# Order of work after the first norm in a hybrid decoder layer: gate projection, norm scale in halves, value tiles

**Profiler page.** One profiled execution on the slowest core, in us unless ns is written; L12 is line 12 of the kernel. 1 busy time (PEld: TensorE's weight loads), 2 busy tenths in 40 slices (PEclk: granted clock), 3 DMA queues, 4 the chain that ended last, 5 costly groups with the idle time before them and its releaser, 6 DMA issues.

```text
span 1283.8 us, 14243 instructions; the slowest of 8 cores (1274.5 to 1283.8 us)
## 1 busy us (share of the span) xinstructions
PE 1243.6 (97%) x5709; PEld 1031.6 (80%) x5709; DVE 716.2 (56%) x781; ACT 474.7 (37%) x620; POOL 457.0 (36%) x290
## 2 busy tenths in 40 slices
PE   6999999999999999999998999999999999999995
PEld 5888888888888888888877888988888788778884
DVE  4744454536354544545457329971145646689877
ACT  4524232332323232423234233610034344548763
POOL 4446272635445454637254443401131312100001
PEclk9999999999999999999998888889999999999998
DMA  8412021211111211112040031114044655598994
GB/s 247 151 63 69 30 82 31 69 50 50 50 50 50 65 37 64 50 50 82 17 120 28 1 102 51 33 34 151 23 149 143 195 173 171 180 336 288 345 311 146
DMA packets 32213, 139.11 MB, mean 108 GB/s; under 512 B 4102, under 2 KB 4486, under 8 KB 24980
## 3 DMA queue, kind: packets, MB, share of 16 engines
q1 hardware_dynamic: 30836, 133.39, 32.4%
q10 hardware_dynamic: 1312, 4.81, 1.1%
HBM read 137.61 MB, written 0.52 MB: 108 GB/s over the span
## 4 chain that ended last, share of the span: by engine, by line
PE 89%; DVE 5%; POOL 1%; ACT 1%; issue 1%; DMA 1%; DVEq 0%; ACTq 0%
PE banks L388 14%; PE banks L390 14%; PE banks L389 14%; PE banks L889 10%; PE banks L891 10%; PE banks L890 10%; PE banks L382 6%; PE banks L384 3%; PE banks L1448 2%; POOL segments L225 1%; PE banks L1501 1%; PE banks L1456 1%; PE banks L1677 1%; PE banks L1636 1%; PE banks L1095 1%
## 5 line engine op out<-in xcount | busy, mean ns | idle before, releaser
L964 DVE SCALAR_TENSOR_TENSOR x_and_later<-banks,x_and_later 128x512 f32<-128x512 f32 x176 | 121.4, 690 | 96.4 <-PE banks L390 96.2
L225 POOL TENSOR_TENSOR segments<-raw,segments 128x1024 fp32r<-128x1024 f32 x32 | 83.8, 2629 | 237.1 <-ACT segments L220 237.1
L573 POOL TENSOR_TENSOR segments<-sums,segments 128x512 fp32r<-128x512 f32 x80 | 111.4, 1398 | 111.6 <-ACT segments L566 111.6
L388 PE MATMUL banks<-mixer_parts 128*128 128x512 f32 x352 | 137.0, 389 | 0.9 <-issue 0.9
L390 PE MATMUL banks<-mixer_parts 128*128 128x512 f32 x352 | 136.9, 389 | 0.0
L389 PE MATMUL banks<-mixer_parts 128*128 128x512 f32 x352 | 136.9, 389 | 0.0
L889 PE MATMUL banks<-x_transposed,segments 128*128 128x512 f32 x320 | 124.5, 389 | 0.0
L890 PE MATMUL banks<-x_transposed,segments 128*128 128x512 f32 x320 | 124.5, 389 | 0.0
L891 PE MATMUL banks<-x_transposed,segments 128*128 128x512 f32 x320 | 124.5, 389 | 0.0
L220 ACT CAST segments<-raw 128x1024 fp32r<-128x1024 f32 x57 | 59.2, 1048 | 146.9 <-DMA raw<-in_w_split 98.5
L586 POOL TENSOR_TENSOR mixer_parts<-mixer,mixer_parts 128x1024 fp32r<-128x1024 f32 x22 | 52.8, 2398 | 169.9 <-ACT mixer_parts L582 169.9
(11 more groups left out here) (263 smaller groups left out, 2632.2 us busy)
## 6 DMA issues: line engine op xcount, KB each, us to landing
mixer<-in_w_own SPq DMA_DIRECT2D x36, 1024.0 KB, 12.1
raw<-in_w_split SPq DMA_DIRECT2D x57, 512.0 KB, 4.1
raw<-in_w_ffn SPq DMA_DIRECT2D x40, 512.0 KB, 4.2
own_weights<-in_w_own SPq DMA_DIRECT2D x12, 1024.0 KB, 12.3
mixer<-in_w_ffn SPq DMA_DIRECT2D x22, 512.0 KB, 4.6
raw<-in_w_own SPq DMA_DIRECT2D x6, 1024.0 KB, 12.8
x_and_later<-in_x_nat ACTq DMA_DIRECT2D x2, 2048.0 KB, 7.7
x_and_later<-in_x_t SPq DMA_DIRECT2D x7, 512.0 KB, 14.1
```

Of the source, the lines that this page charges most:

```text
L225: nc.gpsimd.tensor_tensor(lo, raw[n % 2], hi, ALU.subtract).then_inc(w_split, 1)
L388: nc.tensor.matmul(ps, lh, rh, start=start, stop=False)
L573: nc.gpsimd.tensor_tensor(lo, src, hi, ALU.subtract).then_inc(sem("f_split"), 1)
L964: nc.vector.scalar_tensor_tensor(out=xs, in0=down_ps(o), scalar=0.5 / ALPHA, in1=xs, op0=ALU.mult, op1=ALU.add).then_inc(sem("f_down_evac" ...
```

**Old kernel.**

| | us |
|---|---|
| median of 3 runs | 1311.03 (1286.86 to 1324.74) |
| profiled execution, its own time | 1285.62 |
| span of its slowest core (core 5) | 1283.8 |
| spans of the eight cores | 1274.5, 1278.7, 1278.9, 1278.0, 1282.3, 1283.8, 1277.4, 1279.3 |
| mean granted TensorE clock of these cores | 0.987, 0.983, 0.984, 0.987, 0.967, 0.967, 0.982, 0.985 |
| PE busy | 1243.6 (97%) |
| DVE busy | 716.2 (56%) |
| ACT busy | 474.7 (37%) |
| POOL busy | 457.0 (36%) |
| chain that ended last, by engine | PE 89%, DVE 5%, POOL 1%, ACT 1%, issue 1%, DMA 1% |

**Reference program.**

```python
x = layer_norm(DEEPNORM_ALPHA * x + 0.5 * swiglu(x, ffn_wg[i, 0], ffn_wu[i, 0], ffn_wd[i, 0]),
               ln_g[i, 0], ln_b[i, 0])
mix = token_mix(x, ...)
x = layer_norm(DEEPNORM_ALPHA * x + mix, ...)
...                                   # second feed-forward, per-layer embedding

def token_mix(x, w_in, b_in, b_forget, conv_w, conv_b, ...):
    proj = x @ w_in + b_in
    qk_a, v_a, o_a, i_a, f_a, qkv_b, gates = jnp.split(proj, SPLIT_IDX, axis=-1)
    qk_a = jax.nn.silu(causal_conv(qk_a, conv_w, conv_b))
    ...
    log_f = jax.nn.log_sigmoid((f_a + b_forget).astype(jnp.float32))
    h_a = mlstm_chunkwise(q_a, k_a, v_a, i_a, log_f)     # i_a, log_f: 4 heads x 1024 tokens
    ...
    y_b = stick_breaking_attention(q_b, k_b, v_b)        # 8 heads of 128
```

**Change tried.**

- The gates' weights get a place of their own in SBUF (`IF_HI`). Their projection now stands behind the first piece of the second value group, in two halves with a semaphore each, in banks 0 and 1; ACT evicts them at once.
- The gates' chain on DVE starts ahead of the eviction of value tiles 4 to 7, which now stands in its middle (behind the first scan); the keys come behind the chain. `gates_tensor` moves ahead of the third key.
- The first four token tiles are normalised and scaled in column halves, all of them on DVE (POOL had two of them), so that the first four transpose groups wait for four half tiles. POOL adds the norm's offsets behind all of DVE's scale multiplications (`ln_g` 10), and those of the second half behind two weight splits and the gates' constant.
- Half of the pieces of value tiles 0 and 1 of the second half (`v_begin_tensor`) stand between the second and the third column of the token sums.
- ACT's list between the projections and the score weights is in a new order.

```diff
@@ -235,8 +235,17 @@
             dve.wait_ge(w_hi, n + 1)
             nc.vector.tensor_tensor(lo, raw[n % 2], hi, ALU.subtract).then_inc(sem("w_split_own"), 1)
+        IF_HI = G2R[:, 20480:21504]
         def seg_of(n):
-            return fseg[(n - B_V0) % 4]
+            if n == B_IF:
+                return IF_HI, None
+            return fseg[(n - B_V0 - (n > B_IF)) % 4]
+        def seg_before(n):
+            return n - 5 if B_IF < n < B_IF + 5 else n - 4
         def used(n):
@@ -250,8 +259,6 @@
                 return sem("ka_done"), 2 * B_KA.index(n) + 2
             if n in B_QA:
                 return sem("qa_done"), B_QA.index(n) + 1
-            if n == B_IF:
-                return sem("if_done"), 1
             v = 1 if n >= B_V[1] else 0
             s = n - B_V[v]
             return (sem(f"v{v}_used"), s + 1) if s < 3 else (sem("v_done"), TT * v + TT)
@@ -261,8 +268,11 @@
                 act.wait_ge(sem("ut_done"), KC)
-            if n - 4 >= B_V0:
-                act.wait_ge(*used(n - 4))
+            if n == B_IF:
+                act.wait_ge(sem("fd_lo"), 2 * FI)
+            elif seg_before(n) >= B_V0:
+                act.wait_ge(*used(seg_before(n)))
             else:
                 act.wait_ge(sem("f_mm"), N_PROD)
...
@@ -998,17 +1008,24 @@
             i = FI - 1
             for tt in range(TT):
                 evac(i, 2 * tt)
-                if tt == TT - 1:
-                    ln_gain(dve, 2)
-                    ln_gain(dve, 3)
+                if tt == 6:
+                    ln_gain(dve, 0, HALVES[0])
+                if tt == 7:
+                    ln_gain(dve, 3, HALVES[0])
+                    for n in range(4):
+                        ln_gain(dve, n, HALVES[1])
+                    t_lo(dve, range(1))
                 evac(i, 2 * tt + 1)
+                if tt == 6:
+                    ln_gain(dve, 1, HALVES[0])
+                    ln_gain(dve, 2, HALVES[0])
                 if 1 <= tt <= 4:
                     ln_stats(dve, tt - 1)
                 if tt == 4:
                     ln_variance(dve, 0)
                 if tt == 5:
                     ln_inverse(dve, 0)
-            t_lo(dve, range(2))
+            t_lo(dve, range(1, 2))
             ln_stats(dve, 4)
             ln_stats(dve, 5)
             t_lo(dve, range(2, 4))
@@ -1054,27 +1071,35 @@
             nc.vector.scalar_tensor_tensor(out=shift[:, t4], in0=mv[:, t4, 0], scalar=-1.0, in1=rstd[:, t4],
                                            op0=ALU.mult, op1=ALU.mult).then_inc(sem("ln_rstd"), 1)
-        def ln_normal(act, tt):
+        ALL = slice(0, D)
+        def ln_order(tt, c):
+            return tt + 5 if tt >= 4 else tt + 1 + 4 * (c.start // HALF)
+        def ln_normal(act, tt, c=ALL):
             act.wait_ge(sem("ln_rstd"), 2 * (tt // 4) + 2)
-            nc.scalar.activation(X[:, tt, :], X[:, tt, :], ACT.Identity, bias=shift[:, tt:tt + 1],
+            nc.scalar.activation(X[:, tt, c], X[:, tt, c], ACT.Identity, bias=shift[:, tt:tt + 1],
                                  scale=rstd[:, tt:tt + 1]).then_inc(sem("ln_n"), 1)
-        def ln_gain(dve, tt):
-            dve.wait_ge(sem("ln_n"), tt + 1)
+        def ln_gain(dve, tt, c=ALL):
+            dve.wait_ge(sem("ln_n"), ln_order(tt, c))
             dve.wait_ge(sem("ln_gb_in"), 32)
-            nc.vector.tensor_tensor(X[:, tt, :], X[:, tt, :], lng_t, ALU.mult).then_inc(sem("ln_g"), 1)
+            nc.vector.tensor_tensor(X[:, tt, c], X[:, tt, c], lng_t[:, c], ALU.mult).then_inc(sem("ln_g"), 1)
         def ln_gain_pool(pool, tt):
-            pool.wait_ge(sem("ln_n"), tt + 1)
+            pool.wait_ge(sem("ln_n"), ln_order(tt, ALL))
             pool.wait_ge(sem("ln_gb_in"), 32)
             nc.gpsimd.tensor_tensor(X[:, tt, :], X[:, tt, :], lng_t, ALU.mult).then_inc(sem("ln_g_p"), 1)
         def ln_offset(pool, h):
             pool.wait_ge(sem("ln_tr"), 8 * h + 8)
+            pool.wait_ge(sem("ln_g"), 10)
             for tt in range(4 * h, 4 * h + 4):
                 nc.gpsimd.tensor_tensor(X[:, tt, :], X[:, tt, :], lnb_t, ALU.add).then_inc(sem("ln_y_p"), 1)
@@ -1082,8 +1107,11 @@
             for g in groups:
                 h, k = g // 8, g % 8
-                pe.wait_ge(sem("ln_g"), 2 * h + 2)
-                pe.wait_ge(sem("ln_g_p"), 2 * h + 2)
+                if h:
+                    pe.wait_ge(sem("ln_g"), 10)
+                    pe.wait_ge(sem("ln_g_p"), 2)
+                else:
+                    pe.wait_ge(sem("ln_g"), 4 * (k // 4) + 4)
                 if g >= 4:
                     pe.wait_ge(sem("ln_tr_lo"), g - 3)
@@ -1139,20 +1167,23 @@
             elif c == 1:
                 pe.wait_ge(sem("v_evac"), TT)
+            else:
+                pe.wait_ge(sem("if_evac"), 8)
             for h in range(2):
                 project(seg_of(B_KA[c]), HALVES[h], PS[2 * ka_pair(c) + h]).then_inc(sem("ka_done"), 1)
-        def if_tensor(pe):
-            pe.wait_ge(w_split, B_IF + 1)
+        def if_tensor(pe, h):
+            if h == 0:
+                pe.wait_ge(w_split, B_IF + 1)
             pe.wait_ge(sem("ln_tr_lo"), 16)
-            for h in range(2):
-                for k in range(KC):
-                    c = slice(k * P, k * P + P)
-                    for x in (XH, XL):
-                        last = nc.tensor.matmul(PS[2 + h], seg_of(B_IF)[0][:, c], x[:, k, HALVES[h]],
-                                                start=k == 0 and x is XH, stop=k == KC - 1 and x is XL)
+            for k in range(KC):
+                c = slice(k * P, k * P + P)
+                for x in (XH, XL):
+                    last = nc.tensor.matmul(PS[h], IF_HI[:, c], x[:, k, HALVES[h]],
+                                            start=k == 0 and x is XH, stop=k == KC - 1 and x is XL)
             last.then_inc(sem("if_done"), 1)
         def qa_ps(c):
@@ -1166,18 +1197,15 @@
             project(seg_of(B_QA[c]), TAIL, qa_ps(c)).then_inc(sem("qa_done"), 1)
         def if_scalar(act):
-            act.wait_ge(sem("if_done"), 1)
             act.wait_ge(sem("small_in"), 96)
-            act.wait_ge(sem("ln_y_p"), TT)
-            act.wait_ge(sem("v_evac"), TT)
             for h in range(2):
-                nc.scalar.activation(g_i[:, HALVES[h]], PS[2 + h][0:H_A, :], ACT.Identity, bias=bif_col[0:H_A, :])\
+                act.wait_ge(sem("if_done"), h + 1)
+                nc.scalar.activation(g_i[:, HALVES[h]], PS[h][0:H_A, :], ACT.Identity, bias=bif_col[0:H_A, :])\
                     .then_inc(sem("if_evac"), 1)
-                nc.scalar.activation(f_raw[:, HALVES[h]], PS[2 + h][IF_STEP:IF_STEP + H_A, :], ACT.Identity,
+                nc.scalar.activation(f_raw[:, HALVES[h]], PS[h][IF_STEP:IF_STEP + H_A, :], ACT.Identity,
                                      bias=bif_col[IF_STEP:IF_STEP + H_A, :]).then_inc(sem("if_evac"), 1)
                 for t, o in ((i_low, 2 * IF_STEP), (f_low, 3 * IF_STEP)):
-                    nc.scalar.copy(t[:, HALVES[h]], PS[2 + h][o:o + H_A, :]).then_inc(sem("if_evac"), 1)
+                    nc.scalar.copy(t[:, HALVES[h]], PS[h][o:o + H_A, :]).then_inc(sem("if_evac"), 1)
             act.wait_ge(sem("if_evac"), 8)
             for dst, src in ((g_f, f_raw), (g_t, i_low), (g_u, f_low)):
                 act.dma_start(dst, src).then_inc(sem("g_in"), 16)
@@ -1206,7 +1234,6 @@
             link(nc.vector.tensor_tensor(g_i, g_i, g_t, ALU.add))
             link(nc.vector.scalar_tensor_tensor(out=g_f, in0=g_f, scalar=bf_col[0:H_A, :], in1=g_u, op0=ALU.add,
                                                 op1=ALU.add))
-            beside()
             dve.wait_ge(sem("g_act"), 3)
             link(nc.vector.scalar_tensor_tensor(out=g_u, in0=g_f, scalar=0.0, in1=g_t, op0=ALU.min,
                                                 op1=ALU.subtract))
@@ -1214,6 +1241,7 @@
             dve.wait_ge(sem("const"), CONST + 3)
             link(nc.vector.tensor_tensor_scan(out=g_f, data0=g_u, data1=g_t, initial=0.0, op0=ALU.add, op1=ALU.add))
+            beside()
             link(nc.vector.tensor_tensor(g_i, g_i, g_f, ALU.subtract))
             link(nc.vector.tensor_scalar(g_t, rows, HIDE, -HIDE, ALU.mult, ALU.add))
             link(nc.vector.tensor_tensor(g_i, g_i, g_t, ALU.add))
@@ -1278,6 +1306,8 @@
         def ka_conv(dve, c, h):
             if c == 0:
                 dve.wait_ge(sem("ka_zero"), 2)
+                dve.wait_ge(sem("ln_y_p"), TT)
             dve.wait_ge(sem("ka_evac"), 2 * c + h + 1)
             u = u_pad[c % 2][:, HALF * h:HALF * h + HALF + CONV_W - 1]
             conv(dve, "ka_conv", [(KA[c][:, HALVES[h]], u, c)], HALF, CONV_W * (2 * c + h))
@@ -1306,9 +1336,14 @@
         def v_ps(v, tt):
             return PS[4 * (1 - v) + tt % 4]
-        def v_tensor(pe, v, g, pieces=range(4)):
-            tiles = range(4 * g, 4 * g + 4)
+        def v_begin_tensor(pe):
+            pe.wait_ge(sem("p_ready"), 2)
+            v_tensor(pe, 1, 0, range(2), range(2))
```

(86 more changed lines are left out.)

**Predicted.** PE bounds the kernel where the change acts, DVE only where late. Core 5 wins 5 to 6 us, faster cores most of 11 us beside 2.5 us; minus 8, between them, from 1285.6 us gives 1277 us, range 1260 to 1298.

**After the run.** New time over old: 0.9904, so faster.

The kernel after takes 0.9904 of the time of the kernel before, 95% interval 0.9879 to 0.9929: about 1273 us beside 1285 us, 12 us less (executions of 1272.88 and 1274.83 us). A second comparison on another chip gave 0.9932 (0.9906 to 0.9958). Executions in which the cores of one die ran at a lower granted clock (four of six after, two of six before) are left out on both sides; the medians of all executions, 1323.59 and 1288.41 us, hold them. The profiled execution took 1272.88 us, the eight spans 1265.1 to 1271.1 us.

A forecast was written before the change was run, and what follows sets the result against it.

The forecast's parts named there:

- PE bounds the stretch, and only its gaps can be won: Where the change acts PE bounds, DVE only where late; no matmul is removed, so only PE's gaps, differing by core, close.
- The norm halves win 2.5 us ahead of the first transposes: Core 5 waits 4.9 us for DVE's scale multiplications; half tiles start transposes about 3 us earlier, counted as 2.5 us.
- the 1.2 us: Core 5's PE wait for DVE's scale multiplications ahead of a later transpose group, 1.2 us.
- Value matmuls fill the 2.9 us wait of the token sums: Token sums on core 5: value matmuls, whose operands are ready, should fill PE's 2.9 us wait for DVE.
- A core at the low clock is slowest, wins only 5 to 6 us and sets the time: Core 5, at clock 0.81, has the middle's slack hidden already, wins 5 to 6 us; such a core expected slowest again.
- The faster cores win most of 11 us in the middle, because the gates' chain fills DVE's idle time: 760 to 840 us, core 0: PE idles 4.5 and 6.7 us; the chain fills DVE's 17.1 us idle, winning most of 11.
- The late offsets (POOL's additions for the second half of the tokens, 9 us) stay hidden behind the values: Second half's offsets, POOL 9 us, now ahead of the first convolution; the new waits should stay hidden behind the values.
- The way to the other side: the late offsets and the chain hold the first key, PE gets new gaps, and more cores fall to the low clock: Chain ahead of value evictions; first key's convolution held; costs up to 20 us, 1300 us; slower by over 2%: 0.07.

**Why the prediction came out right, and which of its steps did not.**

The main cause: of the change's three parts two carry the gain. Normalising and scaling the first four tiles in halves on DVE alone took 7.7 us off (0.994), beginning the value tiles between the token sums alone took 5.9 us off (0.9954), and both without the gates' new place gave 0.9885, 14.8 us. The gates' new place with the lists that go with it was worth nothing as it was made: the whole change measured 0.9904 and, on another chip, 0.9932. The forecast was 1277 us, 8 us less and within 2%; 12 us less, about 1273 us, was measured.

- **PE bounds the stretch, and only its gaps can be won.** Right. No matmul went away, and every difference was found as a wait of PE that closed, opened, or left slow matmuls behind it.
- **The norm halves win 2.5 us ahead of the first transposes.** The mechanism was right and the term near: to the first value matmul it was 2.1 us (8.0 to 5.9 us). But this part of the change won more, as PE had a second wait for the same kind of multiplication, ahead of the first transposes of the second half of the tokens (1.2 us on core 5, 3.15 us on core 0). DVE's multiplications of tiles 6 and 7 took 6.51 us on core 0 and 5.47 us on core 5, beside POOL's additions of the norm's offset; with the additions behind them they took 2.8 us, and the wait went. The forecast named the 1.2 us, did not count it, and had no term for what POOL does to DVE's operations. Up to the first key the part came to 6 us.
- **Value matmuls fill the 2.9 us wait of the token sums.** Right, and too small. That wait was read on the slowest core; on core 0, at a higher clock, it was 4.1 us, and PE had a granted clock of 0.50 for 4 us behind it. The part was worth 5.9 us.
- **A core at the low clock is slowest, wins only 5 to 6 us and sets the time.** Wrong. No core of the kernel after stayed at 0.81 in its profiled execution (their mean clocks were 0.985 to 0.991), and most executions of the kernel before, with all its cores between 0.977 and 0.989, took the same 1283 to 1287 us. The low clock of cores 4 and 5 belonged to one execution; and they had lost only 4.0 and 5.5 us by it, with PE idle for 4.0 us between 690 and 850 us on core 5 where core 0 idled 14.4 us.
- **The faster cores win most of 11 us in the middle, because the gates' chain fills DVE's idle time.** This is the step that failed. The chain did begin 25 us earlier on core 0 (730.3 beside 755.4 us), with DVE idle ahead of it for as long as before (16.8 beside 17.0 us). But PE idled 11.4 us between 760 and 840 us on core 0, as much as before (11.2 us), and the keys and queries took 63.8 us beside 64.8 us. The chain's tail, its last five operations, now stood ahead of the first key's eviction and took 16.0 us, not the 9.9 us of before, and PE waited 6.0 us for that eviction. Of the 11 us, 4.1 us were the token sums' wait, which the value tiles filled; ACT's new list opened one of 3.0 us in its place, ahead of the sums.
- **The late offsets (POOL's additions for the second half of the tokens, 9 us) stay hidden behind the values.** Wrong, and it is why the step above failed. They held nothing by their order, but they ran for 11.86 us right beside the tail and slowed it. With these additions alone moved up into POOL's idle 18.5 us, the tail took 7.9 us, the wait was gone, and the kernel took 0.986 of the time of before (0.9839 to 0.9881), 9 us less than the change as it was made, run beside it. The keys and queries then took 55.9 us, near 9 us less than before: what the forecast hoped for in the middle is there, once the additions are out of the way.
- **The way to the other side: the late offsets and the chain hold the first key, PE gets new gaps, and more cores fall to the low clock.** Half of it came: the gap of 6.0 us. Of the other half, in the executions compared no core of the kernel after had a mean clock under 0.983, and 1300 us did not come.

So the total was near partly by luck, as terms missed on both sides met: the two outer parts gave over twice what was counted, and the middle gave nothing.

Why POOL slows DVE: operations of DVE with two inputs in SBUF took 2.0 to 2.1 us more each beside POOL's additions, which take 2.4 us alone and took 3.0 us there, while evictions from PSUM took 0.68 to 0.69 us each beside POOL and without it. The Trainium skill, SBUF — State Buffer, section "SBUF: two separate sides", says that the two engines share one pair of ports as "an exclusive lock, not a bandwidth split", held for a whole instruction, and names VectorE operations with two SBUF inputs against GpSimd operations that read SBUF. The traces agree: the extra time is a little under one POOL operation whatever the size of DVE's, 2.0 us on 1024 columns and 2.0 us on 128.

**What to carry to other kernels.**

Work moved off the critical engine into its idle time is not free if its new neighbour slows it: look up what the other engines do in the window it moves to, above all POOL beside DVE's two-input operations, and move the pair together. Read the waits on a core at the ordinary clock and not only on the slowest one, as a slow clock hides waits that the other cores have. And cut the stretch by events on PE, in both traces and over all cores: a total that fits can be made of two terms that doubled and one that vanished.

**What the hardware showed that was not expected.**

- A DVE operation of 4x128 elements took 0.28 us alone and 2.26 us beside POOL; in a chain of five operations, four of them on 1024 columns, POOL's additions cost 8 us.
- Two cores of a die can run a stretch of some 150 us at a granted clock of 0.80 to 0.81 while the other two of the same die show 0.93 or more: cores 4 and 5 of the kernel before (0.80 and 0.81), cores 2 and 3 of the kernel with POOL's additions moved up (0.81). That is neither 1.2 nor 2.4 GHz but between. In the kernel before PE had just idled 3.9 to 4.9 us ahead of the norm on all eight cores, so that wait alone does not tell them apart; what does stays open. A core at that clock spaced its 512-column matmuls 0.263 us apart instead of 0.227.
- A wait of 4.1 us cost more than itself: behind it, in the kernel before, the granted clock was 0.50 from 836 to 840 us and 0.82 from 840 to 844 us, and the eight matmuls behind it took 3.8 us beside 2.0 us where no wait stood. The 6.0 us wait among the keys did the same (0.53 from 768 to 778 us, and 1.00 in the kernel without that wait). The Trainium skill, TensorE: Matmul & The Clock Gate, section "What's actually happening", says that the default state is throttled and that activity releases it; the trace agrees, with 0.50 behind the wait and 1.00 ahead of it.
